# Hand-over from the first FFN to the mixer: GpSimd's low parts removed, two weight units split during the down products, VectorE reordered, dummy products at entry

**Profiler page.** The page is one execution under the profiler, slowest core; times in us unless marked ns, Lnnn a source line. Parts: engine busy times, 40 slices in busy tenths (PEclk is TensorE's granted clock), DMA queues, the critical chain, the costliest instruction groups (busy, mean ns, idle before and its releaser), DMA issues.

```text
span 848.1 us, 11561 instructions; the slowest of 8 cores (842.4 to 848.1 us)
## 1 busy us (share of the span) xinstructions
PE 812.2 (96%) x4916; PEld 628.2 (74%) x4916; DVE 573.5 (68%) x639; ACT 392.6 (46%) x420; POOL 33.4 (4%) x36
## 2 busy tenths in 40 slices
PE   6999999999999999969999999999999999999984
PEld 5999999999988888848768866555655556666541
DVE  3988888888654323896675459888898888851113
ACT  5654554555432222155543446777667775710000
POOL 0100000000000000251000000000000000000000
PEclk9999999999999999999999999999999999999997
DMA  8523322233374223634436599999999999999991
GB/s 264 173 94 126 106 100 100 100 117 131 102 248 148 100 87 105 199 124 154 150 115 204 153 343 327 341 350 345 332 332 345 344 346 318 335 341 338 342 333 52
DMA packets 27427, 183.71 MB, mean 217 GB/s; under 512 B 3356, under 2 KB 3484, under 8 KB 7152
## 3 DMA queue, kind: packets, MB, share of 16 engines
q1 hardware_dynamic: 26080, 178.92, 62.8%
q0 software_dynamic: 1296, 4.05, 1.7%
HBM read 182.70 MB, written 0.26 MB: 216 GB/s over the span
## 4 chain that ended last, share of the span: by engine, by line
PE 77%; issue 10%; DVE 8%; ACT 3%; POOL 1%; DMA 1%; SPq 0%; POOLq 0%; DVEq 0%; ACTq 0%
PE ps L550 23%; PE ps L551 23%; PE ps L552 23%; DVE w_lo L1562 1%; PE ps L967 1%; DMA xn<-x_tokens 1%; PE ps L561 1%; POOL rstd L2111 1%; DVE stats L1603 1%; PE ps L859 1%; PE ps L1035 1%; DVE xn L1600 1%; POOL w_lo L2119 1%; DVE T_lo L1647 1%; DVE xn L1618 1%
## 5 line engine op out<-in xcount | busy, mean ns | idle before, releaser
L1562 DVE TENSOR_TENSOR w_lo<-raw_more,w_hi 128x2048 fp32r<-128x2048 f32 x41 | 93.9, 2291 | 13.9 <-ACT w_hi L1205 13.7
L1562 DVE TENSOR_TENSOR w_lo<-raw,w_hi 128x2048 fp32r<-128x2048 f32 (+1 forms) x35 | 80.1, 2289 | 21.8 <-ACT w_hi L1205 21.7
L550 PE MATMUL ps<-T_hi,left_hi 128*128 128x256 f32 x320 | 89.6, 280 | 1.1 <-issue 0.5
L551 PE MATMUL ps<-T_lo,left_hi 128*128 128x256 f32 x320 | 89.3, 279 | 0.0
L550 PE MATMUL ps<-w_hi,xo_hi 128*66 128x512 f32 x224 | 89.1, 398 | 0.0
L551 PE MATMUL ps<-w_lo,xo_hi 128*66 128x512 f32 x224 | 88.3, 394 | 0.0
L552 PE MATMUL ps<-w_hi,xo_lo 128*66 128x512 f32 x224 | 88.0, 393 | 0.0
L550 PE MATMUL ps<-B_hi,left_hi 128*128 128x256 f32 x304 | 85.7, 282 | 0.0
L551 PE MATMUL ps<-B_lo,left_hi 128*128 128x256 f32 x304 | 85.4, 281 | 0.0
L1205 ACT ACTIVATE w_hi<-raw_more 128x2048 fp32r<-128x2048 f32 x41 | 78.4, 1911 | 13.5 <-PE ps L552 13.5
L1205 ACT ACTIVATE w_hi<-raw 128x2048 fp32r<-128x2048 f32 (+1 forms) x35 | 64.3, 1837 | 29.2 <-PE ps L552 19.4
(11 more groups left out here) (247 smaller groups left out, 1655.5 us busy)
## 6 DMA issues: line engine op xcount, KB each, us to landing
raw<-stream SPq DMA_DIRECT2D x57, 1024.0 KB, 6.9
raw_more<-stream SPq DMA_DIRECT2D x56, 1024.0 KB, 16.5
raw_block<-stream SPq DMA_DIRECT2D x39, 1024.0 KB, 15.9
raw_freed<-stream SPq DMA_DIRECT2D x6, 1024.0 KB, 31.8
raw<-stream SPq DMA_DIRECT2D x6, 768.0 KB, 4.4
xn<-x_tokens SPq DMA_DIRECT2D x8, 512.0 KB, 7.8
raw_block<-stream SPq DMA_DIRECT2D x2, 576.0 KB, 14.6
raw<-stream SPq DMA_DIRECT2D x2, 512.0 KB, 9.8
```

The costliest lines, as they stand in the source:

```text
L550: pe.matmul(dst, left[0], right[0], start=first, stop=False, **more)
L551: pe.matmul(dst, left[0], right[1], start=False, stop=False, **more)
L1562: dve.tensor_tensor(lo[:, cut], raw[RAW_SLOT[u]][:, cut], hi[:, cut], ALU.subtract).then_inc(w_lo_done, 1)
```

**Starting point.**

| what | value |
|---|---|
| median of 3 runs | 852.95 us (851.98 to 853.28) |
| the profiled execution: its own time | 849.91 us |
| its span on the slowest core (8 cores: 842.4 to 848.1) | 848.1 us |
| busy in the span: TensorE, VectorE, ScalarE, GpSimd | 812.2, 573.5, 392.6, 33.4 us |
| 353.6 to 365.0 us: TensorE busy | 10.66 of 11.40 us |
| 365.0 to 380.0 us: TensorE busy | 9.35 of 15.00 us |
| 365.0 to 380.0 us: VectorE, GpSimd busy | 14.86, 10.23 us |

**Computes.**

```python
def swiglu(x, w_gate, w_up, w_down):
    return (jax.nn.silu(x @ w_gate) * (x @ w_up)) @ w_down
...
    q_sb, k_sb, v_sb, c_q, c_kv, k_rope = jnp.split(x @ w_in, MIX_IN_SPLITS, axis=-1)
...
    q = (rms_norm(c_q, q_norm_g) @ w_uq).reshape(b, s, MLA_HEADS, MLA_NOPE_DIM + MLA_ROPE_DIM)
...
    kv = (rms_norm(c_kv, kv_norm_g) @ w_ukv).reshape(b, s, MLA_HEADS, MLA_NOPE_DIM + MLA_V_DIM)
...
    return jnp.concatenate([out_sb, out_mla], axis=-1) @ w_out
...
    for layer in range(DEPTH):
        j = layer // 2
        f1 = swiglu(x, ffn_w_gate[layer, 0], ffn_w_up[layer, 0], ffn_w_down[layer, 0])
        x = layer_norm(DEEPNORM_ALPHA * x + 0.5 * f1, ln_g[layer, 0], ln_b[layer, 0])
        if layer % 2 == 0:
            m = attention_group_mixer(x, mix_w_in[j], mla_q_norm_g[j], mla_w_uq[j], mla_kv_norm_g[j],
                                      mla_w_ukv[j], mix_w_out[j], cos, sin)
        else:
            m = short_conv_mixer(x, conv_w_in[j], conv_w[j], conv_w_out[j])
        x = layer_norm(DEEPNORM_ALPHA * x + m, ln_g[layer, 1], ln_b[layer, 1])
        f2 = swiglu(x, ffn_w_gate[layer, 1], ffn_w_up[layer, 1], ffn_w_down[layer, 1])
        x = layer_norm(DEEPNORM_ALPHA * x + 0.5 * f2, ln_g[layer, 2], ln_b[layer, 2])
```

**Modification.** GpSimd no longer makes low parts; it keeps the roots. The units CQ+3 and QSB are loaded, and split by ScalarE and VectorE, during the down products (behind the splits of the ninth and the eleventh down unit), into buffers of their own in the space that the hidden activations have left; the low part is written over the raw unit. QSB+1's low part goes to VectorE. The three split slots pass over these two units, so a later unit waits for an earlier one than before. VectorE's order at the hand-over is new: a LayerNorm's centring and scaling are two functions, with a split between them for the third tile. TensorE transposes the fourth tile between QSB and QSB+1 rather than behind QSB+1. The sequence of raw buffers changes with it. At entry TensorE makes 14 products of the identity with itself into a bank that is written over later, as soon as the identity has landed.

```diff
@@ -100,6 +100,15 @@
 U_BLOCKS = U_CQ + SLOTS
+PRE_SPLIT = {U_CQ + 3: (0, 1), U_QSB: (2, 3)}
+LOAD_EARLY = {U_DOWN + 7: U_CQ + 3, U_DOWN + 9: U_QSB}
+def in_order(u):
+    return u + 1 - sum(v < u for v in PRE_SPLIT)
 def split_last(w):
     return max(u for u in range(U_COUT) if u % SLOTS == w)
@@ -109,11 +118,11 @@
     block, more = range(BLOCK0, MORE0), range(MORE0, FREED0)
     slot = [u % SLOTS for u in range(U_BLOCKS)]
-    slot += list(block)
-    slot += [0, 1, 2, block[1], block[4], 0, 1, 2, more[6], more[4], 0, block[2], 1, 2, more[6], block[3], block[4],
-             more[2], more[3], more[4], 0, block[0], more[5], block[2], more[7], more[0], more[1], block[1]]
+    slot += [block[PRE_SPLIT[u][0]] for u in sorted(PRE_SPLIT)]
+    slot += [0, 1, block[4], 2, 0, 1, block[1], block[4], 2, 0, 1, more[6], more[4], 2, block[2], 0, 1, more[6], block[3],
+             block[4], more[2], more[3], more[4], 2, block[0], more[5], block[2], more[7], more[0], more[1], block[1]]
     def by_age(slots):
         return sorted(slots, key=lambda s: max(u for u in range(len(slot)) if slot[u] == s))
@@ -134,7 +143,17 @@
 RAW_SLOT, RAW_FILL = raw_slots()
-W_BEFORE = [max(u - SLOTS, U_DOWN - 1) if u > U_DOWN else None for u in range(U_COUT)]
+def w_before(u):
+    if u <= U_DOWN or u in PRE_SPLIT:
+        return None
+    v = u - SLOTS
+    while v in PRE_SPLIT:
+        v -= SLOTS
+    return max(v, U_DOWN - 1)
+W_BEFORE = [w_before(u) for u in range(U_COUT)]
 C_IDENT = 0
...
@@ -277,6 +293,9 @@
                                                                               ("B21", z0 + 80 * KB))})
         down0_hi = place("down0_hi", [P, UNIT], F32R, z0)
         down0_lo = place("down0_lo", [P, UNIT], F32R, z0 + 8 * KB)
+        pre_hi = {u: place(f"pre_hi{u}", [P, UNIT], F32R, z0 + 52 * KB + 8 * KB * b[1]) for u, b in PRE_SPLIT.items()}
+        pre_lo = {u: place(f"pre_lo{u}", [P, UNIT], F32R, z0 + 52 * KB + 8 * KB * b[0]) for u, b in PRE_SPLIT.items()}
         spare_at = z0 + 36 * KB
         cq_nat = place("cq_nat", [P, Q_RANK], F32, spare_at)
         qsb_nat = place("qsb_nat", [P, SB_W], F32, spare_at + 3 * KB)
...
@@ -456,12 +476,20 @@
         def lo_done(u):
-            if u in POOL_LO:
-                return pool_lo_done, POOL_LO.index(u) + 1
-            return w_lo_done, u + 1 - sum(v < u for v in POOL_LO)
+            if u in PRE_SPLIT:
+                return pre_lo_done, sorted(PRE_SPLIT).index(u) + 1
+            return w_lo_done, in_order(u)
+        def hi_done(u):
+            if u in PRE_SPLIT:
+                return pre_hi_done, sorted(PRE_SPLIT).index(u) + 1
+            return w_hi_done, in_order(u)
         def split_places(u):
+            if u in PRE_SPLIT:
+                return pre_hi[u], pre_lo[u]
             return (down0_hi, down0_lo) if u == U_DOWN else (w_hi[u % SLOTS], w_lo[u % SLOTS])
         def blocks4(u):
...
@@ -495,7 +521,8 @@
         @block.sync
         def _(sp):
-            room = {U_OUT: done(U_UQ + 2), U_OUT + 1: (q_turned, 1), U_OUT + 3: (s_done, GROUP),
+            room = {U_CQ + 3: (left_ready, 3), U_QSB: (left_ready, 7), U_CKV + 1: (left_ready, 11), U_KSB: done(U_CQ + 3),
+                    U_OUT: done(U_UQ + 2), U_OUT + 1: (q_turned, 1), U_OUT + 3: (s_done, GROUP),
                     U_FFN2 + 3: (s_done, HEADS), U_FFN2 + 4: (mla_pv_done, GROUP), U_FFN2 + 5: done(U_VSB + 1),
                     U_FFN2 + 6: done(U_VSB + 1), U_FFN2 + 9: (z_done, 2), U_FFN2 + 10: (z_done, 2),
                     U_FFN2 + 12: (logw_ready, 2), U_FFN2 + 13: (sb_pv_done, 2), U_FFN2 + 14: (sb_pv_done, 2),
@@ -510,9 +537,6 @@
                 elif s >= FREED0:
                     sp.wait_ge(*done(split_last((s - FREED0) // 2)))
-                elif U_BLOCKS <= u < U_BLOCKS + BLOCKS:
-                    sp.wait_ge(left_ready, 2 * (u - U_BLOCKS) + 3)
                 if u in room:
                     sp.wait_ge(*room[u])
@@ -536,7 +560,10 @@
                     sp.wait_ge(product_done, products(U_DOWN - 1, D_P3))
                     for t in range(TT):
                         load_x(t)
-                load_unit(u)
+                if u not in PRE_SPLIT:
+                    load_unit(u)
+                if u in LOAD_EARLY:
+                    load_unit(LOAD_EARLY[u])
             for half in range(2):
                 cut = slice(half * HALF, (half + 1) * HALF)
                 sp.wait_ge(x_done, TT + 2 * 4 + half + 1)
@@ -623,6 +650,8 @@
                                        j == 0, j == 1)
                 return mm
+            for _ in range(14):
+                pe.matmul(ps[:, 7, 0:P], ident, ident, start=True, stop=True)
             turn_first(0)
             turn_first(1)
             turn_first(2)
@@ -746,9 +775,11 @@
                     if between and u == u0 + 1:
                         between()
-            def wide_units(u0, bank, left, halves_ready=None):
+            def wide_units(u0, bank, left, between=None, halves_ready=None):
                 for u in (u0, u0 + 1):
+                    if u > u0 and between:
+                        between()
                     wait_unit(u)
                     if halves_ready:
                         halves_ready(u - u0)
@@ -774,8 +805,7 @@
             rank_units(U_CQ, 4, own_left, lambda: turn_next(2))
             pe.wait_ge(xT_ready, 4)
-            wide_units(U_QSB, 2, own_left)
-            turn_next(3)
+            wide_units(U_QSB, 2, own_left, lambda: turn_next(3))
             for u in (U_CKV, U_CKV + 1):
                 if u > U_CKV:
                     turn_queries()
...
@@ -1202,7 +1232,11 @@
                 if W_BEFORE[u] is not None:
                     act.wait_ge(*done(W_BEFORE[u]))
-                act.activation(split_places(u)[0][:, 0:WIDTH[u]], raw[s][:, 0:WIDTH[u]], ACT.Copy).then_inc(w_hi_done, 1)
+                if u in PRE_SPLIT:
+                    act.wait_ge(left_ready, 2 * PRE_SPLIT[u][1] + 3)
+                act.activation(split_places(u)[0][:, 0:WIDTH[u]], raw[s][:, 0:WIDTH[u]],
+                               ACT.Copy).then_inc(hi_done(u)[0], 1)
             def turn_hi(m, t):
                 for half in range(2):
@@ -1329,26 +1363,26 @@
             for j in range(CHUNKS - 2):
                 left_high(j + 2)
                 split_hi(U_DOWN + SLOTS + j)
+                if j in (5, 7):
+                    split_hi(LOAD_EARLY[U_DOWN + 2 + j])
             turn_hi(TT, 0)
             split_hi(U_CQ + 1)
             turn_hi(TT + 1, 1)
             split_hi(U_CQ + 2)
-            split_hi(U_CQ + 3)
             turn_hi(TT + 2, 2)
-            split_hi(U_QSB)
             split_hi(U_QSB + 1)
             split_hi(U_CKV)
             act.wait_ge(*done(U_QSB - 1))
             act.activation(cq_nat[0:R, :], ps_flat[0:R, 0:Q_RANK], ACT.Square,
                            accum_out=sq_sum[0:R, 0:1]).then_inc(cq_squared, 1)
+            split_hi(U_CKV + 1)
             turn_hi(TT + 3, 3)
-            split_hi(U_CKV + 1)
-            split_hi(U_UQ)
             act.wait_ge(*done(U_CKV - 1))
             act.activation(qsb_nat[0:R, :], ps[0:R, 2, :], ACT.Copy, scale=HD ** -0.5).then_inc(qsb_copied, 1)
+            split_hi(U_UQ)
             act.wait_ge(cq_turned, 1)
             act.activation(cqT_hi[:], ps[:, 3, 0:QK * R].rearrange("p (k n) -> p k n", k=QK),
                            ACT.Copy).then_inc(cqT_hi_done, 1)
@@ -1554,13 +1588,13 @@
                 dve.wait_ge(dve_step, steps[0])
             def split_lo(u):
-                if u >= U_COUT or u in POOL_LO:
+                if u >= U_COUT:
                     return
-                dve.wait_ge(w_hi_done, u + 1)
+                dve.wait_ge(*hi_done(u))
                 cut = slice(0, WIDTH[u])
                 hi, lo = split_places(u)
                 dve.tensor_tensor(lo[:, cut], raw[RAW_SLOT[u]][:, cut], hi[:, cut],
-                                  ALU.subtract).then_inc(w_lo_done, 1)
+                                  ALU.subtract).then_inc(lo_done(u)[0], 1)
             def turn_lo(t):
                 for half in range(2):
@@ -1785,31 +1819,42 @@
             for j in range(CHUNKS - 2):
                 left_low(j + 2)
                 split_lo(U_DOWN + SLOTS + j)
+                if j in (5, 7):
+                    split_lo(LOAD_EARLY[U_DOWN + 2 + j])
             def tile_stats(t):
                 dve.wait_ge(x_in[t], 32)
                 norm_stats(t, P, t, (2 * t, 2 * t + 1), 0.5, 0)
-            def tile_apply(t):
-                norm_apply(t, P, t, 0)
-            tile_stats(0)
-            tile_apply(0)
-            tile_stats(1)
-            tile_apply(1)
+            def tile_centre(t):
+                dve.wait_ge(gb_full, 32)
+                step(dve.scalar_tensor_tensor(xn[:, t, :], xn[:, t, :], mean_var[:, 0:1], gb[:, 0, :], ALU.subtract,
+                                              ALU.mult))
+            def tile_scale(t):
+                settle()
+                dve.wait_ge(rstd_ready, t + 1)
```

(36 more changed lines are left out.)

**Estimate beforehand.** TensorE, otherwise continuously busy, was taken to wait for low parts at the hand-over, with DMA saturated later. 852.95 - 6.3 (hand-over) - 0.6 (entry) = 846.0 us, range 843.5 to 849.0.

**Outcome.** Run time went down by 0.81%.

The changed kernel takes 845.32 us (845.16 to 846.6, 4 runs) against 852.47 us of the kernel before on the same chip (851.73 to 853.28, 4 runs): a ratio of 0.9919, 95% interval 0.9907 to 0.9931. The forecast was 846.0, range 843.5 to 849.0.

A forecast was written before the change was run, and what follows sets the result against it.

The forecast's parts named there:

- The size of the hand-over gain: First FFN to mixer input projections: TensorE's waits for low parts, 6.5 us winnable, of which 6.3 us taken.
- one of 0.94 us at a later unit: Last of four TensorE waits for VectorE, at 404.6 us; the change doesn't touch its unit, so it was left out.
- with next to no margin: Hand-over, VectorE's new order at undisturbed durations: each low part ready when TensorE reaches it, the second query unit only just.
- The reason I gave: Hand-over: VectorE's long chain and GpSimd's disturbance cause the waits; a 1536-column subtraction takes 4.93 us, not 1.75; about 3.2 go.
- The entry: Kernel start: dummies raise the clock before 16.3 us; 13 slow products hold at most 1.2 us, 0.6 estimated won.
- The step that failed: Entry: dummies run before the tokens land and should raise the clock earlier; part of the 0.6 us gain.
- weights and VectorE limit the next product: Entry: reason for estimating only 0.6 us of the at most 1.2 us that the 13 slow products hold.
- The gain survived the DMA-bound stretch: Later stretch, DMA saturated at 341 GB/s: transfers released by the mixer's events start earlier too, so the gain survives.
- a transfer delayed by the rotated raw slots: Saturated stretch, strongest opposing case: three 1 MB loads delayed, 3.1 us each, cost 9.2 us, giving 855.3; slower overall 0.05.

**Why the prediction was right, and where it was not.**

**The main cause is that two weight units are split during the down products, which lets GpSimd's low parts go without more work for VectorE.** At the hand-over from the first FFN to the mixer TensorE waits for VectorE's chain of low parts and LayerNorms. From the first LayerNorm sum to the first copy of keys (means over the cores) the kernel before took 76.63 us and the changed one 69.85. With nothing changed but GpSimd's two low parts moved to VectorE it took 76.86 us; with the early splits, no low parts on GpSimd and VectorE's old order 71.53; with the new order, 69.85. So GpSimd's release alone is worth nothing (-0.2 us), the early splits on top of it 5.3 (with the new order of TensorE and ScalarE, which no run separates), and VectorE's order 1.7. The clearest piece is the unit QSB. With GpSimd's parts moved to VectorE and nothing split early, its low part was ready at 372.86 us and TensorE waited 2.51 us for it; split early, it is ready at 334.52. The parts depend on each other: with the early splits and the new order, but one low part still on GpSimd, the hand-over took 75.1 and 73.9 us on the two cores whose clock came back to 1.00 (the other six fell to 0.81), so most of the gain was gone.

**The size of the hand-over gain was right.** I took 6.3 of 6.5 us of waits, leaving out one of 0.94 us at a later unit. TensorE's waits fell from 5.5 us for VectorE and 1.9 for GpSimd (core 4) to 1.3, and these 1.3 are that 0.94 and a new 0.36 us behind it: all the waits that I counted went. The hand-over became 6.8 us shorter. On cores 0 and 4, whose clock stayed at 1.00, the waits account for 6.1 of that, and 0.7 us is not traced. On the six others the waits before were shorter (on core 7, 4.5 and 1.5 us) and the clock made up for it: on core 7 it was 0.66 from 370 to 375 us, behind a wait of 2.9 us, and 1.00 in the same stretch after. The forecast knew nothing of this clock. That one query unit would be ready "with next to no margin" came out for QSB+1: its low part ended at 375.31 us, and the product that needs it began at 375.37.

**The reason I gave was half right.** I counted the stretching by GpSimd, 4.93 us for a subtraction of 1.75, as a cause of its own, whose going wins 3.2 us at one place. It is real: with the 4.93 us that a LayerNorm's centring of 1.28 took beside GpSimd's other low part, it is 6.8 us in all; and with one low part of 2048 columns back on GpSimd beside the early splits, a 1.28 us instruction of VectorE took 5.50. But it was no gain by itself, because VectorE then has 1.75 + 2.28 us more to do on the path: the kernel with only that changed took 853.94 us against 853.0 of before (ratio 1.0013, 0.9997 to 1.0029). Both are needed: no low part on GpSimd, and no more subtractions on VectorE at that time than before. In the changed kernel QSB+1's 2.28 us come to VectorE there, and QSB's 2.28 us leave.

**The entry had the wrong sign.** I gave the dummy products a gain of 0.6 us, as an early rise of the clock. They cost 1.35 to 1.5 us before the first LayerNorm sum: without them it starts at 340.62 us, with them at 341.97, without the change at 340.48. The step that failed was that the dummies would be over when the tokens land. Each of the 14 shows as two records of 0.22 us, together 6.26 us from 2.74 to 9.0, while the tokens were ready at 6.7. The clock was indeed up at the third tile (1.09 us for its transposes instead of 1.97), but TensorE then waited 2.5 us for ScalarE, whose copies of the first tile came late: the first product started at 14.53 us instead of 13.52. And the clock fell again for 3 us, on the very products that the dummies were to speed up, which makes 1.45 us by the fourth tile's transposes. I had said that weights and VectorE limit the next product there, and did not follow what a later first tile does to ScalarE and to them.

**The gain survived the DMA-bound stretch, as forecast.** From the first copy of keys to the last stage it is 341.14 us before and 341.10 after; the saturated transfers (341 and 340 GB/s) just start earlier. Nothing shows a transfer delayed by the rotated raw slots.

**That the sum came so close is partly luck.** Forecast 6.9 us, measured 852.47 - 845.32 = 7.15. The marks account for 5.3 us up to the last FFN: 6.8 won and 1.5 lost, where I had 6.3 and 0.6 won. The other 1.8 us come from no step of the forecast. At a clock of 0.81 the last stage itself is not shortened: from its start to the end, cores there take 91.1 to 91.4 us after and 91.0 to 91.3 in the kernel before with GpSimd's parts moved to VectorE. But the time is that of the slowest core, and which cores are at 0.81 differs between executions. Cores of the same clock, over all executions, have a mean span of 850.01 us before (96 cores) and 843.57 after (14) at mean clocks of 0.97 to 0.984, and of 844.33 (79) and 838.68 (18) above 0.989. So the change wins 5.65 to 6.44 us at equal clock. Where the 0.3 to 1.1 us above the marks' 5.3 come from is not shown, nor is the rest of the 7.15; that it lies in which cores were at 0.81 is likely.

**What to carry to other kernels.**

When two engines feed a third, count the work on the chain that the third waits for, not the stretching alone: here removing a contention of 6.8 us won nothing while the work came back to the same place; with two units' work moved to where VectorE idled, the hand-over fell by 5.3 us. Look for idle time and dead buffer space ahead of a hand-over and do its preparations there. Time dummy products against the first real operand: here those that outlasted its arrival by 2.3 us delayed the engines behind, and the clock that they had raised fell again after the next wait, of 2.5 us.

**What the runs showed of the hardware.**

GpSimd and VectorE don't share here, one waits: VectorE's 1.28 us instruction with two inputs in SBUF, begun 0.2 us after GpSimd's subtraction of 4.63 us, took 5.50 and ended 1.1 us behind it. The Trainium skill, "SBUF — State Buffer", section "Terms", calls the port pair that the two share an exclusive lock, held for the full instruction, whose loser blocks; the 5.50 us agree.

With one low part back on GpSimd, and so a stall of TensorE of 3 us, the kernel took 868.14 us instead of 845.32: behind the stall TensorE was granted 0.50, and then six of eight cores had 0.81 for some 170 us, until about 550 us, where the changed kernel had 1.00. That the stall brought the 0.81 on is likely and not shown. The last stage shows 0.81 in most executions, on two to eight cores. Where it is not all eight, the others are at 1.00 (the changed kernel: core 0 in the first line, core 7 in the second; busy time of PE, PEld, DVE, ACT, POOL, granted clock, DMA share, GB/s):

```profile
780.00:800.00 20.00, 20.00 (x152) 10.51 (x148) 2.57 (x7) 1.25 (x4) 0.00 (x0) 1.00 1.00 337
```

```profile
780.00:800.00 20.00, 20.00 (x128) 10.00 (x126) 2.15 (x6) 1.12 (x3) 0.00 (x0) 0.81 0.99 336
```

The Trainium skill, "TensorE: Matmul & The Clock Gate", section "Part 1: The HAM clock gate", names a peak-current limit of 13/16 that takes a whole die; the level agrees, but here cores of one die differ (0.994 and 0.978 as means over the run on cores 0 and 2 of the profiled execution of the changed kernel). Why the 0.81 comes behind the stall was not tried.
